# Two sets of q, k and v in the stick-breaking stage of a decoder layer

**Profiler page.** The page is one execution under the profiler, slowest core; times in us unless marked ns, Lnnn a source line. Parts: engine busy times, 40 slices in busy tenths (PEclk is TensorE's granted clock), DMA queues, the critical chain, the costliest instruction groups (busy, mean ns, idle before and its releaser), DMA issues.

```text
span 2207.1 us, 25718 instructions
## 1 busy us (share of the span) xinstructions
PE 2068.6 (94%) x10216; PEld 1712.9 (78%) x10216; DVE 825.6 (37%) x865; ACT 527.8 (24%) x744; POOL 994.3 (45%) x497
## 2 busy tenths in 40 slices
PE   7999999999989889898979998979999999999995
PEld 6888888788777777787768886768888888888884
DVE  5647457200165565325362225351222112112115
ACT  2413224101154455210152223151100000000013
POOL 4232232433344444345865545864444433433375
PEclk9999999999999999999979999989999999999997
DMA  5021020111100000011112110101111111111112
GB/s 185 32 74 67 29 86 29 39 49 49 44 20 20 20 20 29 29 48 38 59 46 77 57 57 29 48 29 48 48 48 48 48 48 48 48 56 48 44 42 76
DMA packets 31045, 107.95 MB, mean 49 GB/s; under 512 B 3472, under 2 KB 4880, under 8 KB 29968
## 3 DMA queue, kind: packets, MB, share of 16 engines
q1 hardware_dynamic: 27648, 93.56, 12.2%
q10 hardware_dynamic: 3344, 13.63, 1.7%
HBM read 102.99 MB, written 4.19 MB: 49 GB/s over the span
## 4 chain that ended last, share of the span: by engine, by line
PE 85%; DVE 8%; ACT 2%; issue 2%; POOL 1%; DMA 0%; POOLq 0%; DVEq 0%; ACTq 0%; SPq 0%
PE unit L415 23%; PE unit L421 23%; PE unit L419 23%; PE aux L575 2%; PE aux L579 2%; PE aux L581 2%; PE aux L393 1%; PE aux L395 1%; PE aux L394 1%; PE aux L537 1%; PE unit L528 1%; PE unit L393 1%; PE unit L395 1%; PE unit L394 1%; DVE ln_t L1434 1%
## 5 line engine op out<-in xcount | busy, mean ns | idle before, releaser
L269 POOL TENSOR_TENSOR w_hi<-w_raw,one 128x1024 fp32r<-128x1024 f32 (+1 forms) x130 | 244.8, 1883 | 886.7 <-PE unit L415 886.7
L415 PE MATMUL unit<-x_lo,w_hi 128*128 128x512 f32 x1440 | 563.9, 392 | 13.2 <-POOL w_lo L283 11.1
L421 PE MATMUL unit<-x_hi,w_lo 128*128 128x512 f32 x1440 | 561.8, 390 | 0.0
L419 PE MATMUL unit<-x_hi,w_hi 128*128 128x512 f32 x1440 | 561.6, 390 | 0.0
L272 POOL TENSOR_TENSOR w_lo<-w_raw,w_hi 128x1024 fp32r<-128x1024 f32 (+1 forms) x130 | 323.1, 2485 | 10.2
L415 PEld LDWEIGHTS unit<-x_lo,w_hi 128*128 128x128 f32 x1440 | 271.1, 188 | 72.2 <-POOL w_lo L283 11.1
L421 PEld LDWEIGHTS unit<-x_hi,w_lo 128*128 128x128 f32 x1440 | 271.0, 188 | 56.8
L419 PEld LDWEIGHTS unit<-x_hi,w_hi 128*128 128x128 f32 x1440 | 271.2, 188 | 55.8
L415 PE MATMUL unit<-a_lo,w_hi 128*128 128x512 f32 x608 | 240.0, 395 | 9.8 <-DVE a_lo L1346 9.8
L421 PE MATMUL unit<-a_hi,w_lo 128*128 128x512 f32 x608 | 238.9, 393 | 0.0
L419 PE MATMUL unit<-a_hi,w_hi 128*128 128x512 f32 x608 | 238.0, 391 | 0.0
(11 more groups left out here) (256 smaller groups left out, 3299.2 us busy)
## 6 DMA issues: line engine op xcount, KB each, us to landing
w_raw<-stream SPq DMA_DIRECT2D x156, 512.0 KB, 3.2
rope_sb<-rope ACTq DMA_DIRECT2D x8, 1024.0 KB, 6.5
w_raw<-stream SPq DMA_DIRECT2D x16, 448.0 KB, 3.2
acc<-xT ACTq DMA_DIRECT2D x8, 512.0 KB, 9.6
outT<-y_out SPq DMA_DIRECT2D x16, 256.0 KB, 2.1
mem_raw<-memT ACTq DMA_DIRECT2D x1, 1024.0 KB, 5.3
ident<-consts SPq DMA_DIRECT2D x1, 64.0 KB, 8.1
causal<-consts SPq DMA_DIRECT2D x1, 64.0 KB, 9.1
```

What stands on the lines that cost most here:

```text
L269: pool.tensor_tensor(w_hi[s][:, 0:width], w_raw[:, s, 0:width], one[:].to_broadcast([P, width]), ALU.mult).then_inc(w_hi_done, 1)
L415: x = pe.matmul(out, w_hi[s][:, wk], lo[:, k, cols], start=first, stop=False, skip_group_check=True)
L419: pe.matmul(out, w_hi[s][:, wk], hi[:, k, cols], start=False, stop=False, skip_group_check=True)
L421: last = pe.matmul(out, w_lo[s][:, wk], hi[:, k, cols], start=False, stop=(k == kts - 1), skip_group_check=True)
```

**Timings so far.**

| | us |
|---|---|
| median of three runs (2206.86 to 2207.92) | 2207.74 |
| the profiled execution | 2209.05 |
| its span | 2207.1 |
| PE busy in the span | 2068.6 (94%) |
| DVE / ACT / POOL busy | 825.6 / 527.8 / 994.3 |

**Computes.**

```python
h = x @ w_in
sb_q, sb_k, sb_v = ...          # 8 heads of 64
z    = einsum('bhqd,bhkd->bhqk', sb_q * 64 ** -0.5, sb_k)
later = cumsum(log_sigmoid(-z), reversed over the keys, masked) - own term
w    = where(mask, exp(log_sigmoid(z) + later), 0)     # strictly causal
y_sb = einsum('bhqk,bhkd->bhqd', w, sb_v) @ w_sb_o
y_ret = retention branch @ w_ret_o
mix  = (gates[0] * y_sb + gates[1] * y_ret) @ w_mix_o
x    = layer_norm(alpha * x + mix)   # then memory attention, then SwiGLU
```

**Modification.** There are two sets of sq, sk, sv and beta; a pair works on one while the fills write the other. The second set overlays acc, so the retention branch is stored to DRAM before the steps and loaded back after them. The fills' q and k go from PSUM straight into the set's hi (ScalarE) and lo (VectorE) halves; v goes to a buffer vT and is turned in step 1 of the next pair, between turn_w and the values. Fills are spread anew: steps 0 to 3 of every pair hold half a fill each, steps 4 to 7 a whole one, in the order k, q, v. The mask of both heads is one instruction, and a fill's weight split is divided over the two heads' turns on GpSimd. The core of the diff:

```diff
+        with ExitStack() as st:
+            stick_set(st, 1)
         acc = sb(ctx, "acc", [P, KT, SEQ])
...
+            def single_hi(c):
...
+            def single_lo(c):
...
-                    if hd == 0 and g in FILL_STARTS:
-                        single(FILL_STARTS[g] + 1)
+                    if g in FILL_SPLITS:
+                        (single_lo if hd else single_hi)(FILL_SPLITS[g])
...
-                if qt == 0:
-                    pe.wait_ge(qk_split, 2 * p)
+                if p and qt == 0:
+                    pe.wait_ge(fill_drained, 6 * p - 2)
...
+            def turn_next_v(p):
+                pe.wait_ge(fill_drained, 6 * p)
+                pe.wait_ge(wt_split, 2 * QT * p + 2)
+                for b in range(QT):
+                    x = pe.transpose(aux[:, b // 4, b % 4 * P:(b % 4 + 1) * P], vT[:, b * P:(b + 1) * P], ident[:])
+                x.then_inc(v_turned, 1)
...
                 if g:
                     turn_w(g - 1, 1)
-                    sb_values(g - 1, 0)
-                if g < STEPS:
-                    for use, piece in fill_slot(g, 1):
-                        fill(use, piece)
-                if g:
+                    if p and qt == 1:
+                        turn_next_v(p)
+                        fill(*fill_slot(g, 1))
+                        sb_values(g - 1, 0)
+                    else:
+                        sb_values(g - 1, 0)
+                        if g < STEPS:
+                            fill(*fill_slot(g, 1))
                     sb_values(g - 1, 1)
...
+                act.wait_ge(unit_drained[1], n + (U_GRET // 2 + 1))
+                act.dma_start(ret_branch[bass.ds(n, 1)].rearrange("a p t -> p (a t)"),
+                              acc[:, bass.ds(n, 1), :].rearrange("p a t -> p (a t)")).then_inc(acc_saved, 16)
...
-                    if qt == QT - 1 and p < SB_PAIRS - 1:
-                        act.wait_ge(z_ready, 2 * g + 2)
-                        act.wait_ge(fill_drained, 8 * (p + 1))
-                        act.activation(sq_hi[:], next_q, ACT.Copy, scale=SB_DIM ** -0.5).then_inc(qk_hi, 1)
-                        act.activation(sk_hi[:], next_k, ACT.Copy).then_inc(qk_hi, 1)
                 if g:
                     split_w(g - 1, 1)
+                if p and qt == 1:
+                    act.wait_ge(v_turned, p)
+                    act.activation(sv_hi[p % 2][:], aux[:, 0:2, :].rearrange("p b (t d) -> p (b t) d", d=P), ACT.Copy
+                                   ).then_inc(sv_hi_done, 1)
...
-                if g and qt == 0 and g < STEPS:
-                    act.activation(sv_hi[:].rearrange("p b d -> p (b d)"), next_v, ACT.Copy).then_inc(sv_hi_done, 1)
+            act.wait_ge(sbo_stored, 8 * SB_PAIRS)
+            for n in range(KT):
+                act.dma_start(acc[:, n, :], ret_branch[n]).then_inc(acc_back, 16)
...
-                    if qt == QT - 1 and p < SB_PAIRS - 1:
-                        dve.wait_ge(qk_hi, 2 * p + 3)
-                        dve.scalar_tensor_tensor(out=sq_lo[:], in0=next_q, scalar=SB_DIM ** -0.5, in1=f32(sq_hi[:]),
-                                                 op0=ALU.mult, op1=ALU.subtract).then_inc(qk_split, 1)
-                        dve.wait_ge(qk_hi, 2 * p + 4)
-                        dve.tensor_tensor(sk_lo[:], next_k, f32(sk_hi[:]), ALU.subtract).then_inc(qk_split, 1)
...
+                if p and qt == 1:
+                    dve.wait_ge(sv_hi_done, p + 1)
+                    dve.tensor_tensor(sv_lo[p % 2][:], aux[:, 0:2, :].rearrange("p b (t d) -> p (b t) d", d=P),
+                                      f32(sv_hi[p % 2][:]), ALU.subtract).then_inc(sv_split, 1)
...
+            dve.wait_ge(acc_back, 16 * KT)
             for k in range(4):
                 dve.wait_ge(sbo_hi_done, k + 1)
...
-    at = {(0, 0): (0, 0), (0, 1): (0, 1), (1, 0): (1, 0), (1, 1): (1, 1), (2, 0): (2, 0), (2, 1): (2, 1),
-          (3, 0): (3, 0), (3, 1): (4, 0), (4, 0): (4, 1), (4, 1): (5, 0), (5, 0): (6, 0), (5, 1): (6, 1),
-          (6, 0): (7, 0), (6, 1): (7, 1)}
-    return [(8 * p + at[qt, slot][0], at[qt, slot][1])] if (qt, slot) in at else []
...
+FILL_USE = (0, 0, 1, 1, 2, 3, 4, 5)
...
+    per = 2 if qt < 4 else 4
+    first = (4 * (qt % 2) if qt < 4 else 0) + per * slot
+    return 6 * p + FILL_USE[qt], range(first, first + per)
...
+FILL_ENDS = {8 * p + qt: 6 * p + FILL_USE[qt] for p in range(SB_PAIRS) for qt in (1, 3, 4, 5, 6, 7)}
+FILL_SPLITS = {8 * p + qt: CH_SB + 4 + 3 * p + j for p in range(SB_PAIRS) for j, qt in enumerate((2, 5, 7))}
```

More of the change, by code:

```diff
@@ L71, in half, with layer_program @@
     return slice(hf * HALF, (hf + 1) * HALF)
-def layer_program(nc, xT, memT, stream8, stream7, params, rope, consts, outT):
+def layer_program(nc, xT, memT, stream8, stream7, params, rope, consts, ret_branch, outT):
     ctx = ExitStack()
@@ L85, in layer_program, with stick_set @@
         x_lo = sb(ctx, "x_lo", [P, KT, SEQ], F32R)
+        sq_hi, sq_lo, sk_hi, sk_lo, sv_hi, sv_lo, beta = [], [], [], [], [], [], []
+        def stick_set(stack, j):
+            for to, name in ((sq_hi, "sq_hi"), (sq_lo, "sq_lo"), (sk_hi, "sk_hi"), (sk_lo, "sk_lo")):
+                to.append(sb(stack, f"{name}{j}", [P, SEQ], F32R))
+            for to, name in ((sv_hi, "sv_hi"), (sv_lo, "sv_lo")):
+                to.append(sb(stack, f"{name}{j}", [P, QT, P], F32R))
+            beta.append(sb(stack, f"beta{j}", [P, 2, SEQ]))
+        with ExitStack() as st:
+            stick_set(st, 1)
         acc = sb(ctx, "acc", [P, KT, SEQ])
@@ L121, in layer_program @@
             sb_out = sb(st, "sb_out", [P, 4, SEQ])
-            gate_sb = sb(st, "gate_sb", [P, EARLY, SEQ])
-            next_vT, next_v, next_k, next_q = gate_sb[:, 0, :], gate_sb[:, 1, :], gate_sb[:, 2, :], gate_sb[:, 0, :]
             with ExitStack() as s2:
[L125 to L128, removed]
+                stick_set(s2, 0)
                 stick = sb(s2, "stick", [P, 2, SEQ + 1])
                 wT_hi, wT_lo = sb(s2, "wT_hi", [P, 2, SEQ], F32R), sb(s2, "wT_lo", [P, 2, SEQ], F32R)
+                vT = sb(s2, "vT", [P, SEQ])
+            for pieces in (sq_hi, sq_lo, sk_hi, sk_lo, sv_hi, sv_lo, beta):
+                pieces.reverse()
+            gate_sb = sb(st, "gate_sb", [P, EARLY, SEQ])
             with ExitStack() as s2:
@@ L194, in layer_program @@
         stick_edge, fill_ready, fill_drained = sem("stick_edge"), sem("fill_ready"), sem("fill_drained")
-        qk_hi, qk_split, sv_hi_done, sv_split, z_ready, z_masked, z_read, stick_scanned = (
-            sem(n) for n in ("qk_hi", "qk_split", "sv_hi_done", "sv_split", "z_ready", "z_masked", "z_read",
+        qk_hi, fill_hi, v_turned, sv_hi_done, sv_split, z_ready, z_masked, z_read, stick_scanned = (
+            sem(n) for n in ("qk_hi", "fill_hi", "v_turned", "sv_hi_done", "sv_split", "z_ready", "z_masked", "z_read",
                              "stick_scanned"))
+        acc_saved, acc_back = sem("acc_saved"), sem("acc_back")
         w_ready, wt_ready, wt_hi, wt_split, sbo_ready, sbo_stored = (
@@ L301, in single @@
                                    ).then_inc(w_split, 1)
+            def single_hi(c):
+                pool.wait_ge(w_loaded[c % 2], (c // 2 + 1) * 16)
+                pool.wait_ge(chunk_started, c)
+                pool.tensor_tensor(w_hi[c % 2][:], w_raw[:, c % 2, :], one[:].to_broadcast([P, D]), ALU.mult
+                                   ).then_inc(w_hi_done, 1)
+            def single_lo(c):
+                pool.wait_ge(w_hi_done, c + 1)
+                pool.tensor_tensor(w_lo[c % 2][:], w_raw[:, c % 2, :], f32(w_hi[c % 2][:]), ALU.subtract
+                                   ).then_inc(w_split, 1)
             def residual(m, first, chunk, by_drain, width, splits):
@@ L364, in _ @@
                     pool.wait_ge(stick_scanned, 2 * g + hd + 1)
-                    pool.tensor_tensor(beta[:, hd, 0:n], beta[:, hd, 0:n], stick[:, hd, SEQ - n + 1:SEQ + 1], ALU.mult
-                                       ).then_inc(w_ready, 1)
-                    if hd == 0 and g in FILL_STARTS:
-                        single(FILL_STARTS[g] + 1)
+                    pool.tensor_tensor(beta[g % 2][:, hd, 0:n], beta[g % 2][:, hd, 0:n],
+                                       stick[:, hd, SEQ - n + 1:SEQ + 1], ALU.mult).then_inc(w_ready, 1)
+                    if g in FILL_SPLITS:
+                        (single_lo if hd else single_hi)(FILL_SPLITS[g])
             split(CH_GSB + 1, CH_MIX + 2 - CH_GSB - 1, 8 * P)
@@ L509, in _ @@
             for b in range(QT):
-                t = pe.transpose(u[:, b * P:(b + 1) * P], next_vT[:, b * P:(b + 1) * P], ident[:])
+                t = pe.transpose(u[:, b * P:(b + 1) * P], vT[:, b * P:(b + 1) * P], ident[:])
             t.then_inc(unit_ready, 1)
@@ L519, in logits @@
                 pe.wait_ge(z_read, 2 * g)
-                if qt == 0:
-                    pe.wait_ge(qk_split, 2 * p)
+                if p and qt == 0:
```

(151 more changed lines are left out.)

**Outcome.** The edit hardly moved the run time (+0.39%).

The changed kernel took 2215.79 us (median of five, 2212.49 to 2218.51) against 2207.74 us: a ratio of 1.0039, with a 95% interval of 1.0024 to 1.0053. It is slower by 8 us, where 24 us less had been forecast. The profiled execution is the quickest of the five, 2212.49 us with a span of 2210.5 us.

What follows compares the result with a forecast made beforehand. TensorE was taken to set the stick-breaking stage's pace wherever it has projection pieces. Gains of 34 us, less 6 for turning v and 5 for steps 0 to 3, net 23 to 24 us: 2184 us, between 2172 and 2197.

Steps and rivals of the forecast that it cites:

- the boundary's 21.7 us: TensorE's three gaps of about 7.2 us at the pair boundaries, where step 7 had no piece; counted as gone.
- the rewriting of q, k and v would leave the boundary: At pair boundaries, VectorE and ScalarE no longer rewrite the single set; the other fills half by half straight from PSUM.
- steps 0 to 3 with half their pieces: Mask-to-weights chain of 3.1 us, roughly covered by 2.9 us of pieces and the values; 0.3 us on sixteen steps, 5 us.
- the strongest way to a slower kernel: Early steps miss every moved piece: sixteen times 2.9 us, 46 us, plus 6 for v; about 2226 us; slower overall 0.04.
- The turning of v in step 1: Values wait in step 1 for a ScalarE copy and 1.22 us subtraction: about 2 us per boundary, 6 in all.
- The store and reload of the branch: The branch's store and reload around the stick-breaking steps should hide behind the projections before and after; no time counted.
- the slow clock: Matmuls run slow for a while after a boundary gap; 2 us per boundary counted as gained.

**Why the prediction was wrong.**

The main cause of the 8 us more: the new spread asks TensorE to begin a fill (a piece of the projections that it puts between a step's logits and its values) with new weights in step 6 of a pair and in step 0 of the next, but GpSimd splits those weights only in steps 5 and 7, in order between the two heads' weights, and is done too late. TensorE waited 26.8 us in front of fills, 2.9 us at each of four steps 6 and 5.0 us at each of three boundaries. With the splits moved from steps 5 and 7 to steps 4 and 6, and no other engine's order touched, that wait was zero and the kernel took 2179.1 us, 36.7 us less than the changed kernel and 1.3% less than the one before.

- **The step that failed** was that steps 4 to 7 now all carry two pieces, so the boundary's 21.7 us are gone. It took a piece that is placed for a piece that is ready. The diff showed the splits' new places, and the profile of the kernel before their cost (1.88 us for the high and 2.49 us for the low half of a chunk of weights, together 4.4 us), but the sum had no term for them, and the way named to a slower kernel was another one. The missing term measured 26.8 us of waits, and 8.1 us of busy time that went with them: in the stage TensorE was busy for 275.0 us at a mean granted clock of 0.96, and for 267.0 us at 0.99 with the splits moved.
- **That the rewriting of q, k and v would leave the boundary** was right. The longest wait at a boundary for the weights' low half (wT_lo), 7.25 us before, was 0.4 us with the fills' splits moved, and the values' waits for it fell from 28.9 to 5.7 us in all. With two sets but the pieces laid as before it was 3.30 us, and the kernel took 2195.0 us.
- **The steps 0 to 3 with half their pieces**, put at 5 us, came out at that number by luck. With the splits moved there is one wait of 1.36 us in each pair, 5.4 us together, but the missing pieces do not make it: it stands in step 3, where VectorE's scan of 512 columns, beside the low half of a split on GpSimd, takes 2.75 us (in the first pair) against 1.38 us on average in the kernel before, and the values' wT_lo comes right behind that scan. What had been named as the strongest way to a slower kernel (46 us there) did not happen: 2.9 us of pieces and the values cover these short chains nearly whole.
- **The turning of v in step 1**, put at 2 us per boundary: 1.13 us in front of the turning and 1.03 us behind it, 2.2 us. Right.
- **The store and reload of the branch**, taken as hidden: right. The first logits start at 593.40 us before and at 593.41 us after, so the store delayed nothing ahead of the stage. With the splits moved, VectorE waits 17.4 us for the reload, but TensorE, at the gate projections by then, has no wait from their start at 876.62 us until 975.2 us, and the one there (1.4 us) is for a_lo, which the kernel before has too. VectorE's wait (total, times, longest):

```profile
DVE sbo_lo L1375 <- DMA acc<-ret_branch: 17.4, 1, 17.4
```

- **The sum** gave 2184 us, and the kernel with the splits moved took 2179.1 us: the stage shrank from 311.9 to 283.2 us, 28.7 us where 23 to 24 had been counted. TensorE's idle time fell by 20.7 us, where the waits in the sum came to about 17, and its busy time by 8.0 us, where 6 had been put for the slow clock. So the terms that were in the sum came to roughly the right size together; one was missing.

How much of the 36.7 us the split of step 5 and that of step 7 are worth alone was not run; TensorE's waits in front of the fills behind them are 11.7 and 15.1 us, and 3.1 us more in the last step, for weights behind the last split, went with them.

**What to carry to other kernels.**

When work of the pacing engine is moved into a gap, follow each of its operands back to the engine that makes it: the producer's place in its own in-order queue must move with the consumer, by at least the producer's time and what stands ahead of it there. A producer that can start as soon as its buffer is free should stand in the step in which that happens, not in the last one before its use. Swapping it with its neighbour in the same step was not enough here. With both halves of a split put ahead of the second head's weights in steps 2, 5 and 7, TensorE still waited 15.9 us for splits, and 16.1 us more for those weights, 13.4 us of it behind the split of step 2, where they had not waited for it before; the kernel took 2216.5 us.

**What the runs showed of the hardware.**

VectorE and GpSimd held each other up in this stage, which the sum had not counted. VectorE's scans in steps 7 and 8 of the changed kernel:

```profile
657.29 2.84 DVE L1332 TENSOR_TENSOR_SCAN stick<-stick 128x1024 f32<-128x1024 f32 x1 [0.41 <-ACT stick L934]
...
663.89 2.46 DVE L1332 TENSOR_TENSOR_SCAN stick<-stick 128x128 f32<-128x128 f32 x1 [0.51 <-ACT stick L934]
```

The scan of 128 columns, which reads stick in SBUF for both of its inputs, took 2.46 us and ended 0.29 us after GpSimd's w_lo (663.73 to 666.06 us), which had begun 0.16 us ahead of it; with the splits moved from steps 5 and 7 to steps 4 and 6 the same scan met no split and took 0.43 us. The other way round, the high half of a split that GpSimd began at 657.94 us, during the 1024-column scan, took 3.88 us, against 1.90 us in step 4 of the kernel with the splits moved, and ended 1.7 us after that scan. The Trainium skill ("SBUF — State Buffer", section "Who interferes with whom") says that a VectorE instruction with two SBUF inputs and a GpSimd instruction that reads SBUF contend, and that the port pair they share is an exclusive lock; both rows agree.

In the changed kernel this made the fills' waits longer, but it is not what made them. Had the high half taken 1.90 us, the second head's multiplication could have begun 1.65 us earlier in step 7, when its scan ended (660.13 us), and 1.4 us earlier in step 5, where the high half took 3.34 us. By this estimate some 16 of the 26.8 us stay. With the splits moved, the high halves still took 2.68 us on average (3.25 us in the changed kernel), and no fill waited for a split. What the same stretch does cost there stands in step 3 of each pair; the first pair, with the splits moved:

```profile
610.64 2.39 POOL L322 TENSOR_TENSOR w_lo<-w_raw,w_hi 128x1024 fp32r<-128x1024 f32 x1
611.36 2.75 DVE L1332 TENSOR_TENSOR_SCAN stick<-stick 128x512 f32<-128x512 f32 x1 [1.15 <-ACT stick L934]
614.04 0.53 DVE L1338 TENSOR_TENSOR wT_lo<-aux,wT_hi 128x384 fp32r<-128x384 f32 x1
614.62 0.27 PE L415 MATMUL aux<-wT_lo,sv_hi 128*64 128x128 f32 x1 [1.37 <-DVE wT_lo L1338]
```

The scan is 1.37 us longer than the 1.38 us that one of 512 columns took on average in the kernel before, and TensorE, behind the subtraction that follows it, waits 1.37 us. That the one is the cause of the other is read from these rows; a run without the split beside the scan was not made. Such a stretch costs only where someone is waiting for its end.
